# S5 preparation by power rows: four transposes instead of sixteen jobs, GpSimd in pieces of 128 and 160 elements, table angles on VectorE

**Profile.** The page is one execution under the profiler, slowest core; times in us unless marked ns, Lnnn a source line. Parts: engine busy times, 40 slices in busy tenths (PEclk is TensorE's granted clock), DMA queues, the critical chain, the costliest instruction groups (busy, mean ns, idle before and its releaser), DMA issues.

```text
span 1222.1 us, 24460 instructions
## 1 busy us (share of the span) xinstructions
PE 1181.8 (97%) x10684; PEld 1113.0 (91%) x10684; DVE 856.5 (70%) x953; ACT 531.9 (44%) x675; POOL 434.5 (36%) x575
## 2 busy tenths in 40 slices
PE   6899999999999987999999999999999999999998
PEld 5786788999899977999999999898889999999998
DVE  5699898877679489847896343758885566666633
ACT  2130243543234254436454333466488535444331
POOL 7999689999989526400000001000000031000000
PEclk9899999999999999999999999999999999999999
DMA  9982777988887565374655455444333454545541
GB/s 346 395 329 104 243 257 263 360 301 324 324 313 269 213 234 194 119 256 152 233 181 188 159 205 181 160 143 145 132 136 129 151 182 164 195 154 203 190 159 66
DMA packets 112122, 258.18 MB, mean 211 GB/s; under 512 B 5120, under 2 KB 8848, under 8 KB 111888
## 3 DMA queue, kind: packets, MB, share of 16 engines
q1 hardware_dynamic: 83056, 196.18, 45.1%
q10 hardware_dynamic: 25504, 46.81, 10.8%
q0 software_dynamic: 3456, 13.63, 2.9%
HBM read 241.93 MB, written 14.68 MB: 210 GB/s over the span
## 4 chain that ended last, share of the span: by engine, by line
PE 69%; POOL 15%; issue 2%; DVE 1%; ACT 0%; DMA 0%; DVEq 0%; POOLq 0%
PE bank L1987 69%; POOL tabw L741 6%; POOL tabw L738 3%; POOL prep L746 3%; POOL tabw L746 1%; POOL tabw L777 1%; POOL tabw L779 0%; DMA prep<-in_s_bc 0%; POOL tabw L758 0%; PE bank L2560 0%; POOL s_wout L794 0%; DVE h_in L1408 0%; POOL memory_kv L774 0%; ACT prep L1076 0%; ACT ada_slot_split L919 0%
## 5 line engine op out<-in xcount | busy, mean ns | idle before, releaser
L1987 PE MATMUL bank<-squares_split,ring_split 128*128 128x256 f32 x1056 | 299.4, 284 | 0.0
L1987 PEld LDWEIGHTS bank<-squares_split,ring_split 128*128 128x128 f32 x1056 | 203.4, 193 | 0.0
L1380 DVE SCALAR_TENSOR_TENSOR ada_acc<-ada_slot,cact,ada_acc 128x512 f32<-128x512 f32 x150 | 134.8, 899 | 5.1
L1987 PE MATMUL bank<-ada_slot_split,ring_split 128*128 128x256 f32 x432 | 122.3, 283 | 0.0
L1432 DVE TENSOR_TENSOR ring_split<-ring,ada_slot_split 128x2048 fp32r<-128x2048 f32 (+1 forms) x31 | 70.1, 2264 | 55.8 <-ACT ada_slot_split L919 55.8
L1987 PE MATMUL bank<-big_split,ring_split 128*128 128x256 f32 x352 | 99.5, 283 | 0.0
L831 POOL TENSOR_TENSOR y_cat<-y_cat,tmp 128x512 f32<-128x512 f32 x8 | 10.7, 1339 | 235.8 <-DVE tmp L1891 235.8
L817 POOL TENSOR_TENSOR squares<-squares 128x512 f32<-128x512 f32 x4 | 5.5, 1384 | 240.7 <-ACT squares L1137 194.5
L1987 PE MATMUL bank<-big_split,ada_slot_split 128*128 128x256 f32 x296 | 84.9, 287 | 0.0
L1987 PEld LDWEIGHTS bank<-ada_slot_split,ring_split 128*128 128x128 f32 x432 | 82.9, 192 | 0.0
L1432 DVE TENSOR_TENSOR ring_split<-ring,tabw_split 128x2048 fp32r<-128x2048 f32 x22 | 50.4, 2291 | 41.3 <-ACT tabw_split L919 41.3
(11 more groups left out here) (440 smaller groups left out, 3865.6 us busy)
## 6 DMA issues: line engine op xcount, KB each, us to landing
ring<-in_w_fc SPq DMA_DIRECT2D x32, 2048.0 KB, 8.8
ada_slot<-in_ada_w ACTq DMA_DIRECT2D x20, 2048.0 KB, 11.3
ring<-in_w_in SPq DMA_DIRECT2D x18, 2048.0 KB, 8.3
ring<-in_w_ffn_gate SPq DMA_DIRECT2D x5, 2048.0 KB, 7.9
ring<-in_w_ffn_up SPq DMA_DIRECT2D x5, 2048.0 KB, 7.8
ring<-in_w_ffn_down SPq DMA_DIRECT2D x5, 2048.0 KB, 7.9
ring<-in_w_out SPq DMA_DIRECT2D x4, 2048.0 KB, 8.2
ring<-in_w_branch SPq DMA_DIRECT2D x3, 2048.0 KB, 8.0
```

The source lines that it names most:

```text
L1380: stt(acc, w[:, slab, :], cact[:, slab:slab + 1], acc, ALU.mult, ALU.add)\
L1987: return pe.matmul(*args, skip_group_check=True, **kw)
```

**Timings so far.**

| engine | busy us | share | instructions |
|---|---|---|---|
| TensorE matmul (PE) | 1181.8 | 97% | 10684 |
| TensorE weight load (PEld) | 1113.0 | 91% | 10684 |
| VectorE (DVE) | 856.5 | 70% | 953 |
| ScalarE (ACT) | 531.9 | 44% | 675 |
| GpSimd (POOL) | 434.5 | 36% | 575 |

**Reference program.**

```python
dt = exp(log_step)[..., None]
mag = exp(lr * dt)
ab_re, ab_im = mag * cos(li * dt), mag * sin(li * dt)
den = lr * lr + li * li
nr, ni = ab_re - 1.0, ab_im
f_re, f_im = (nr * lr + ni * li) / den, (ni * lr - nr * li) / den
bb = f * b                                   # complex, (2, G, P, 16)
h[t] = ab * h[t-1] + bb @ u[t]               # per direction; reversed for direction 1
y = Re(c_f @ h_f) + Re(c_b @ h_b) + d * u
```

**Change tried.** The `wt` jobs, their copies and their halves of the stores go. GpSimd computes the small scalars and the powers of the step early (44 instructions); four transposes by TensorE (`axt`) turn the powers into rows, which go through HBM and come back broadcast over partitions, so that the input weights are made in the layout in which they are stored, from a copy of b laid out that way by the host. Both weights of a block are made in 48 instructions of 128 or 160 elements instead of 32 of 128 or 256. Table angles are made by VectorE in one go for all 64 steps (16 instructions over 4096 elements a partition in all), their sines and cosines by ScalarE. The `kl` jobs move to earlier places.

```diff
-WT_AFTER = {4: 2, 9: 3, 13: 4}
-KL_AFTER = {2: 1, 7: 2, 11: 3, 15: 4}
+KL_AFTER = {1: 2, 6: 3, 12: 4}
 SIDE_ADA = {0: 15, 1: 16, 2: 17, 3: 18, 4: 19, 5: 20}
-SIDE_WT = {1: 5, 3: 6, 5: 7}
-SIDE_KL = {2: 5, 4: 6}
+SIDE_KL = {0: 5, 3: 6}
...
+            pool.wait_ge(s("s5d"), 15)
+            step(tt(re_1, mag, c1, ALU.mult))
+            step(tt(im_1, mag, s1, ALU.mult))
+            settled()
+            step(tt(t0, re_1, re_1, ALU.mult))
+            step(tt(t1, im_1, im_1, ALU.mult))
+            step(tt(t2, re_1, im_1, ALU.mult))
+            settled()
+            step(tt(re_2, t0, t1, ALU.subtract))
+            step(tt(im_2, t2, t2, ALU.add))
+            settled()
+            two_re, two_im = (v.unsqueeze(1).broadcast_to([P, 2, 64]) for v in (re_2, im_2))
+            step(tt(pairs[0][:, 0:2], two_re, pw_re[:, 0:2], ALU.mult))
+            step(tt(pairs[1][:, 0:2], two_im, pw_im[:, 0:2], ALU.mult))
+            step(tt(pairs[2][:, 0:2], two_re, pw_im[:, 0:2], ALU.mult))
+            step(tt(pairs[3][:, 0:2], two_im, pw_re[:, 0:2], ALU.mult))
+            settled()
+            step(tt(pw_re[:, 2:4], pairs[0][:, 0:2], pairs[1][:, 0:2], ALU.subtract))
+            step(tt(pw_im[:, 2:4], pairs[2][:, 0:2], pairs[3][:, 0:2], ALU.add))
+            settled()
+            for r, v in enumerate((pw_re, pw_im)):
                 for d in range(2):
...
+                    src = v[:, 0:3, :].rearrange("p e (k d q) -> p e k d q", k=8, d=2)[:, :, :, d, :]
+                    step(pool.tensor_copy(power_rows[:, 1:4, :, d, :, r] if d else power_rows[:, 2::-1, :, d, :, r], src))
+            assert done[0] == POWER_STEPS
...
+            load_rows()
+            pool.dma_start(tabw[:, 1024:2048], a["s5_b"][0]).then_inc(s("rows_in"), 16)
             pool.dma_start(bc[0], a["s5_bc"][0]).then_inc(s("bc_in0"), 16)
             for k in range(8):
+                pool.wait_ge(s("rows_in"), 32 * (k + 1))
+                settled()
+                for n in range(8):
+                    step(tt(x_part[:, n], x_b[:, n, ::-1, :], x_pow[:, n, 1:2, :].broadcast_to([P, 2, 64]), ALU.mult))
+                settled()
+                for n in range(8):
+                    step(tt(x_b[:, n], x_b[:, n], x_pow[:, n, 0:1, :].broadcast_to([P, 2, 64]), ALU.mult))
+                settled()
+                for r, op in ((0, ALU.subtract), (1, ALU.add)):
+                    for n in range(0, 8, 2):
+                        step(tt(x_b[:, n:n + 2, r, :], x_b[:, n:n + 2, r, :], x_part[:, n:n + 2, r, :], op))
                 if k:
                     job_wait(pool, f"kl{k - 1}")
                     pool.wait_ge(s("wout_out"), 16 * k)
+                settled()
+                pool.dma_start(win_d[k], tabw[:, 1024:2048]).then_inc(s("win_out"), 16)
                 if k < 7:
+                    k_next[0] = k + 1
+                    load_rows()
                     pool.dma_start(bc[(k + 1) % 2], a["s5_bc"][k + 1]).then_inc(s(f"bc_in{(k + 1) % 2}"), 16)
+                pool.wait_ge(s(f"bc_in{k % 2}"), 16 * (k // 2 + 1))
                 n_ = slice(8 * k, 8 * k + 8)
+                c_re, c_im = (c_in[k % 2][:, :, r, :].unsqueeze(2).broadcast_to([P, 8, 5, 16]) for r in range(2))
+                by_re, by_im = (g[:, n_, :].unsqueeze(3).broadcast_to([P, 8, 5, 16]) for g in (g_re, ng_im))
+                out_re, out_im = (c_pow[:, :, r, :].rearrange("p n (j c) -> p n j c", j=5) for r in range(2))
+                halves = [slice(n, n + 2) for n in range(0, 8, 2)]
+                for n in halves:
+                    step(tt(out_re[:, n], c_re[:, n], by_re[:, n], ALU.mult))
+                for n in halves:
+                    step(tt(out_im[:, n], c_re[:, n], by_im[:, n], ALU.mult))
+                for n in halves:
+                    step(tt(c_part[:, n], c_im[:, n], by_im[:, n], ALU.mult))
+                settled()
+                for n in halves:
+                    step(tt(out_re[:, n], out_re[:, n], c_part[:, n], ALU.add))
+                settled()
+                for n in halves:
+                    step(tt(c_part[:, n], c_im[:, n], by_re[:, n], ALU.mult))
+                if k < 7:
+                    pool.wait_ge(s("win_out"), 16 * (k + 1))
+                    pool.dma_start(tabw[:, 1024:2048], a["s5_b"][k + 1]).then_inc(s("rows_in"), 16)
+                settled()
+                for n in halves:
+                    step(tt(out_im[:, n], out_im[:, n], c_part[:, n], ALU.subtract))
+                settled()
+                assert done[0] == c_steps(k)
                 pool.dma_start(wout_d[k].rearrange("p (n r m) -> p n r m", n=8, r=2), c_pow).then_inc(s("wout_out"), 16)
...
+            def of_set(i):
+
+                v, k, n = TABLE_SETS[i]
+                both = v.rearrange("p (k c f) -> p k c f", k=n, c=2)
+                return both[:, :, 0], both[:, :, 1]
+
+            def table_sines(i):
+
+                act.wait_ge(s("angle"), 4 * i + 4)
+                cosine, sine = of_set(i)
+                act.activation(sine, cosine, ACT.Sin, scale=2 * PI_SAFE).then_inc(s("s5a"), 1)
+                act.activation(cosine, cosine, ACT.Sin, scale=PI_SAFE).then_inc(s("s5a"), 1)
+
+            def table_cosines(i):
+
+                cosine, _ = of_set(i)
+                v, k, n = TABLE_SETS[i]
+                act.wait_ge(s("s5a"), SINES_DONE)
+                act.activation(cosine, cosine, ACT.Square).then_inc(s("s5a"), 1)
+                act.wait_ge(s("s5a"), SQUARES_DONE[i])
+                act.activation(cosine, cosine, ACT.Identity, scale=-2.0, bias=one[:, :]).then_inc(s("s5a"), 1)
+                act.wait_ge(s("s5a"), TABLES_DONE[i])
+                act.dma_start(tab_d[k:k + n].rearrange("k p f -> p k f"), v.rearrange("p (k f) -> p k f", k=n))\
+                    .then_inc(s("tab_out_set" if i < 2 else "tab_out_late"), 16)
 
...
+                if n == 0:
+                    job_wait(act, "axt")
+                    act.activation(rowed, ps("axt")[:, :].rearrange("p (j g s) -> p j g s", j=4, g=2), ACT.Copy).then_inc(s("s5a"), 1)
+                    act.wait_ge(s("s5a"), ROWS_COPIED)
+                    act.dma_start(pw_d.rearrange("m p s -> p m s"), rs[:, :].rearrange("p (m s) -> p m s", m=8)).then_inc(s("rows_out"), 16)
...
+                if j == 0:
+                    for i in range(4):
+                        table_sines(i)
+                    for i in range(2):
+                        table_cosines(i)
...
+                if j == 0:
+                    for i in (2, 3):
+                        table_cosines(i)
+                elif j == 1:
...
-            def s5_weights_out(k):
-
-                for d in range(2):
-                    job_wait(act, f"wt{k}.{d}")
-                    if k:
-                        act.wait_ge(s(f"win_out{d}"), 16 * k)
-                    act.activation(w_stage[d], ps(f"wt{k}.{d}")[:, :], ACT.Copy).then_inc(s("wtc"), 1)
-                for d in range(2):
-                    act.wait_ge(s("wtc"), 2 * k + d + 1)
-                    act.dma_start(win_d[k][:, 512 * d:512 * d + 512], w_stage[d]).then_inc(s(f"win_out{d}"), 16)
-
...
+            def s5_angles():
+
+                link(ts(sc[9], sc[6], 4 / (2 * np.pi), None, ALU.mult))
+                link(ts(sc[8], sc[9], ROUND, None, ALU.add))
+                link(ts(sc[8], sc[8], ROUND, None, ALU.subtract))
+                link(tt(turn4, sc[9], sc[8], ALU.subtract))
+                for i, (v, k, n) in enumerate(TABLE_SETS):
+                    both = v.rearrange("p (k c f) -> p k c f", k=n, c=2)
+                    angle, spare = both[:, :, 0], both[:, :, 1]
+                    tt(angle.rearrange("p k (n t) -> p k n t", n=8),
+                       turn4[:, 8 * k:8 * k + 8 * n].rearrange("p (k n) -> p k n", k=n).unsqueeze(3).broadcast_to([P, n, 8, 64]),
+                       steps64.unsqueeze(1).unsqueeze(1).broadcast_to([P, n, 8, 64]), ALU.mult).then_inc(s("angle"), 1)
+                    dve.wait_ge(s("angle"), 4 * i + 1)
+                    ts(spare, angle, ROUND, None, ALU.add).then_inc(s("angle"), 1)
+                    dve.wait_ge(s("angle"), 4 * i + 2)
+                    ts(spare, spare, ROUND, None, ALU.subtract).then_inc(s("angle"), 1)
+                    dve.wait_ge(s("angle"), 4 * i + 3)
+                    tt(angle, angle, spare, ALU.subtract).then_inc(s("angle"), 1)
...
+            ada(1)
+            begin("axt")
+            pe.wait_ge(s("s5_in"), 32)
+            pe.wait_ge(s("pool_const"), 11)
+            pe.wait_ge(s("pool_step"), POWER_STEPS)
+            for j in range(4):
+                last = pe.transpose(ps("axt")[:, P * j:P * j + P], by_row[:, P * j:P * j + P], ident[:, :])
+            end(last)
+            for k in range(2, EARLY_ADA):
...
-            def s5_weights(k):
-
-                pe.wait_ge(s("tab_step"), x_steps(k))
-                for d in range(2):
-                    begin(f"wt{k}.{d}")
-                    for q in range(4):
```

(176 more changed lines are left out.)

141 lines of the change are left out of this document (46 added, 95 removed), and 4 rows, old and new, of the table jobs.

**Predicted.** TensorE, busy 97% of the span, was taken to bound the kernel. Turning products -14.6, GpSimd waits -2.5, VectorE's angles +3 and new waits +2 gave about -12 us, 1209.7 us; predicted 1210 us, range 1203 to 1220.

**After the run.** The edit cost 1.0% of the run time.

The kernel after takes 1234.3 us in the median of four runs (1231.5 to 1240.6) against 1220.8 us before (1218.1 to 1222.3): ratio 1.010, 95% interval 1.0076 to 1.0124. It is slower by some 13 us, where 1210 us had been forecast. The profiled execution has a span of 1229.7 us and is the fastest of its four, so its trace shows about 8 us of the difference; the last long stretch of layer 1 starts at 508.45 us before and at 515.75 us after and lasts the same, so all of it lies in layer 0 and the start of the S5.

What follows compares the result with a forecast made beforehand.

Steps and rivals of the forecast that it cites:

- strongest way to the other side: GpSimd's block loop: pieces and reload of b take 38 us or more, lag jobs wait, about 1228 us; slower 0.08.
- The turning jobs off TensorE's list: TensorE in layer 0: 512 products of 16.7 us go, the second block's 2.08 us give nothing, so 14.6 us gained.
- GpSimd's pace: GpSimd's loop over the blocks: 48 pieces take 24 us a block, about 32 us with contention and loads.
- The allowance of 1 to 2 us for new waits: TensorE waiting for GpSimd's blocks, which it asks for every 30 to 35 us: 1 to 2 us lost.
- The angles on VectorE: VectorE before the ada sum: 18.7 us of angles replace about 8 us of scalars; TensorE loses 2 to 4 us.
- The four transposes in the start: TensorE's start, which waits for weights anyway: the added transposes cost 0 to 1 us.

**Why the prediction was wrong.**

The main cause of the slower time is GpSimd's loop over the eight blocks. With 48 instructions (pieces) of 128 and 160 elements a block takes 42.1 us, where the old 32 instructions took 33.1 us: a piece that meets VectorE ends only after a whole VectorE instruction. The loop starts its first store 51 us earlier and ends its last one 12.5 us later than before, and TensorE, whose lag jobs stand between the FFN's matmuls, waits 24.8 us for it from 150 to 430 us, 13.8 us of that at one job. With half of the pieces left out these waits were gone and the kernel took 1221.0 us (one run), 13 us less and the time of before. The prediction had this as its strongest way to the other side, at 38 us or more a block and about 1228 us, and gave a slower kernel a chance of 0.08. The lag jobs were also moved to earlier places; that was not tested by itself, but with half of the pieces the same places cost no wait for GpSimd.

Why GpSimd is so slow: eight pieces took 3.4 us while VectorE stood still and 11.6 us while it worked without a break. A piece is not stretched evenly. Of 64 pieces of one kind the shortest has 0.443 us, the middle one 0.467 us and the longest 6.92 us, and a long piece ends about 0.3 us after a VectorE instruction does: 2.50 us beside one of VectorE's splits (instructions over 128x2048 elements, 2.55 us here), 0.91 us beside an ada sum (products of the modulation weights, 128x512 elements, 0.83 us). The Trainium skill, in "SBUF — State Buffer", section "SBUF: two separate sides", says that a VectorE instruction with two inputs in SBUF and a GpSimd instruction that reads SBUF exclude each other for a whole instruction; these rows agree, and the longest piece of seven of the loop's other eight groups is 2.50 to 2.59 us, about one split (2.3 to 2.55 us). The 6.92 us is longer than any one VectorE instruction near it: it stands beside convolution steps of 0.47 us that followed each other without a gap, and ends 0.3 us after the last of them; GpSimd's spans are rough, and no run took this apart. The same arithmetic in 24 and in 12 instructions brought GpSimd's work on a block from 38.8 us to 29.4 and 23.2 us, so the number of instructions counts more than the elements. But then VectorE's ada sums rose from 0.87 us to 1.06 and 1.21 us, TensorE waited for those, and the kernel took 1225.0 us (one run) and 1238.7 us. Merging the pieces moves the cost to VectorE.

Step by step:

- The turning jobs off TensorE's list, put at -14.6 us. The time did come off the list (TensorE is busy 14.4 us less), but it was not what ended layer 0, and this step failed even without GpSimd's new loop. In the kernel before, GpSimd's last store of output weights went out at 413.45 us and TensorE took up the last lag job at 415.70 us: GpSimd was already just in time. With 15 of 16 turning products left out of the kernel before, and nothing else changed, it took 1222.3 us, ratio 1.0007 (0.9987 to 1.0026). Of the 12.9 us that its trace has fewer for these products, 7.8 us came back as waits (4.6 us for GpSimd, 3.2 us for VectorE's split before the FFN), and from 150 to 430 us the granted clock fell from 0.99 to 0.97; TensorE took up the last lag job only 1.2 us earlier. The prediction took a TensorE at 97% with 2.5 us of waits for GpSimd as slack on GpSimd's side; it was a loop that arrived with 2 us to spare.
- GpSimd's pace, put at 32 us a block from 0.45 us for a piece of 128 elements. That row was an undisturbed piece (the shortest after has 0.443 us), and the 8 us a block added for contention and loads came from no row. It measured 42.1 us: 38.8 us for the pieces and five issues of transfers, the rest waits for the reload of b and for TensorE. The allowance of 1 to 2 us for new waits became 22.3 us (24.8 us instead of 2.5 us). The waits cost more than their length: in the 30 us around the longest, TensorE's granted clock was 0.77 of full speed, between its two levels of 1.2 and 2.4 GHz, and over 150 to 430 us 0.95 instead of 0.99.
- The traffic, which the sum left out altogether. The power rows come back broadcast, 512 KB a block, and b in the new layout is another 512 KB. From 140 to 430 us GpSimd's queue carried 16.91 MB instead of 9.96 MB, in a stretch in which the DMA engines were busy 0.82 of the time (0.81 before). With half of the pieces left out TensorE waited for no block, but for VectorE's splits and sums behind late weights, and the shorter list gained nothing. With 14 loads left out too (the power rows and b read for the first block alone), the kernel took 1202.4 us, ratio 0.9838 (0.9795 to 0.9881), and a panel of FFN weights landed in 11.2 us instead of 14.9 us. So the loads were worth 16 to 19 us in that kernel: they hid a gain of 17.5 us against before. How much of it is the weights that land sooner, how much the granted clock (0.99 instead of 0.96) and how much GpSimd's earlier end was not taken apart. Leaving out only the reloads of b, with all pieces, gave 1227.1 us, ratio 1.0031 (1.0018 to 1.0045).
- The angles on VectorE, put at 18.7 us and a loss of 2 to 4 us. They took 15.9 us (40.70 to 56.64 us), since the instructions were longer than 512 elements and cost less per element (1.22 us for two operands of 1024 elements against 0.68 us for 512), and the ada sum began 2.1 us late, within the 4 us allowed. The loss was given back, which the prediction had not foreseen: with GpSimd idle from 34 to 78 us the first 44 convolution steps took 17.50 us instead of 24.37 us, VectorE waited for the rotary products at 104.95 us where it had reached them at 114.06 us, and TensorE's wait at 132 us vanished. By the start of the first output projection TensorE was 1 us ahead, even with the first lag job moved before it.
- The four transposes in the start, put at 0 to 1 us. They took 0.9 us, and the first projection began 1.9 us later (38.78 instead of 36.85 us). This is small, and was made good by the point above.

**What to carry to other kernels.**

A producer that is "just in time" shows hardly a wait on the engine it feeds (2.5 us here): compare the time of its last result with the time at which the consumer takes it up, before counting on time saved at the consumer. Price small GpSimd instructions by rows in which VectorE works beside them, and look at what larger ones do to VectorE. This change saved matmuls by a round trip through HBM and paid for it in the stretch where the weights stream, so the bytes of such a trip belong into the sum with its instructions.

**What the runs showed of the hardware.**

The contention between GpSimd and VectorE worked both ways and depended on the size of GpSimd's pieces: at the same arithmetic GpSimd's busy time from 150 to 430 us fell from 251.6 us (48 pieces a block) to 190.7 (24) and 150.3 (12), while VectorE's rose from 204.6 to 231.1 and 251.0 us. While VectorE ran, a long GpSimd piece ended 0.24 to 0.40 us after a VectorE instruction (all 121 pieces above 0.7 us from 150 to 430 us). A piece of 128 elements that takes 0.45 us undisturbed has a row of 6.92 us in a stretch in which VectorE ran convolution steps without a break.
